# Router logits of four token tiles at once, with the tokens moving through TensorE and turned back by four transpositions

### What is the reference?

```python
def hierarchical_moe(x, w_rg, b_rg, w_re, b_re, w1, w3, w2):
    xf = x.reshape(-1, D)
    p_group = jax.nn.softmax((xf @ w_rg).astype(jnp.float32) + b_rg, axis=-1)     # 4 groups
    g_sel = jnp.argmax(p_group, axis=-1)
    e_logits = ((xf @ w_re).astype(jnp.float32) + b_re).reshape(T, N_GROUPS, EXPERTS_PER_GROUP)
    e_in = jnp.take_along_axis(e_logits, g_sel[:, None, None], axis=1)[:, 0]
    top_v, top_i = lax.top_k(e_in, TOP_K)
    ...

def _trunk(...):
    for i in range(DEPTH):
        ...                                                    # h = mixer(x), ends in o @ w_o
        x = layer_norm(ALPHA * x + h, ln_g[i, 0], ln_b[i, 0])
        f = hierarchical_moe(x, w_rg[i], b_rg[i], w_re[i], b_re[i], w1[i], w3[i], w2[i])
        x = layer_norm(ALPHA * x + f, ln_g[i, 1], ln_b[i, 1])
```

### Which lines change?

Four tiles are gathered in `x1T` (512 tokens wide) before they are routed. `route(group)` then does eight products with the router's weights standing and the 512 tokens moving, so that the logits come out as rows of logits by tokens in `ps_l`. ScalarE copies them to SBUF (`flatten`), TensorE transposes them back in four pieces (`turn_logits`), and VectorE adds the bias to four tiles in one instruction. `copy_x` no longer waits for `route` of the tile before. In the diff, names of semaphores and the list of them are left out.

```diff
+    ROUTED = 4
...
-        x1T = sb("x1T", [P, KC, P])
+        x1T = sb("x1T", [P, KC, ROUTED * P])
+        flat = sb("flat", [P, ROUTED * P])
...
-        ps_l = ps("ps_l", [P, P])
+        ps_l = ps("ps_l", [P, ROUTED * P])
...
-                def route(t):
-                    pe.wait_ge(x1T_done, 2 * t + 2)
-                    if t == 0:
+                def route(group):
+
+                    pe.wait_ge(x1T_done, 2 * ROUTED * (group + 1))
+                    if group == 0:
                         pe.wait_ge(route_loaded, 64)
                     else:
 
-                        pe.wait_ge(logits_done, t)
+                        pe.wait_ge(logits_done, group)
                     for k in range(KC):
-                        done = pe.matmul(ps_l[:], x1T[:, k, :], wr[:, k, :], start=(k == 0), stop=(k == KC - 1))
+                        done = pe.matmul(ps_l[:], wr[:, k, :], x1T[:, k, :], start=(k == 0), stop=(k == KC - 1))
+                    done.then_inc(in_rows, 1)
+
+                def turn_logits(group):
+                    pe.wait_ge(flattened, group + 1)
+                    for t in range(ROUTED):
+                        done = pe.transpose(ps_l[:, bass.ts(t, P)], flat[:, bass.ts(t, P)], ident[:])
                     done.then_inc(routed, 1)
...
                     project(t, 1)
-                    if t >= 2:
-                        route(t - 2)
+                    if t >= 2 and (t - 2) % ROUTED == 0 and t > 2:
+                        turn_logits((t - 2) // ROUTED - 1)
+                    if t >= 2 and (t - 2) % ROUTED == ROUTED - 1:
+                        route((t - 2) // ROUTED)
                 for t in range(TILES - 2, TILES):
                     turn_x(t)
-                    route(t)
+                route(TILES // ROUTED - 1)
+                turn_logits(TILES // ROUTED - 1)
...
                 def copy_x(t):
                     for h in range(2):
                         act.wait_ge(x1_turned, 2 * t + h + 1)
-                        if t:
-
-                            act.wait_ge(routed, t)
-                        act.activation(x1T[:, 4 * h:4 * h + 4, :], ps_x[:, h], ACT.Copy).then_inc(x1T_done, 1)
+                        act.activation(x1T[:, 4 * h:4 * h + 4, bass.ts(t % ROUTED, P)], ps_x[:, h], ACT.Copy
+                                       ).then_inc(x1T_done, 1)
+
+                def flatten(group):
+                    act.wait_ge(in_rows, group + 1)
+                    if group:
+
+                        act.wait_ge(routed, group)
+                    act.activation(flat[:], ps_l[:], ACT.Copy).then_inc(flattened, 1)
...
                     if t >= 2:
+                        if t > 2 and (t - 2) % ROUTED == 0:
+                            flatten((t - 2) // ROUTED - 1)
                         copy_x(t - 2)
...
                 for t in range(TILES - 2, TILES):
                     copy_x(t)
+                flatten(TILES // ROUTED - 1)
...
-                def keep_logits(t):
-                    dve.wait_ge(routed, t + 1)
-                    dve.tensor_tensor(logits[:, t], ps_l[:, 0:N_LOGITS], br[:], ALU.add).then_inc(logits_done, 1)
+                def keep_logits(group):
+                    dve.wait_ge(routed, group + 1)
+                    dve.tensor_tensor(logits[:, ROUTED * group:ROUTED * (group + 1)],
+                                      ps_l[:].rearrange("p (t n) -> p t n", t=ROUTED)[:, :, 0:N_LOGITS],
+                                      br[:].unsqueeze(1).to_broadcast([P, ROUTED, N_LOGITS]), ALU.add
+                                      ).then_inc(logits_done, 1)
...
-                    if t >= 3:
-                        keep_logits(t - 3)
+                    if t >= 2 * ROUTED and t % ROUTED == 0:
+                        keep_logits(t // ROUTED - 2)
...
-                for t in range(TILES - 2, TILES):
-                    keep_logits(t)
+                keep_logits(TILES // ROUTED - 1)
```

More of the change, by code:

```diff
@@ L1163, in merge_and_norm @@
          middle, outer, merges, o_turned, o_hi, o_lo, projected, added, halves, stepped, aggregated, var_done, guessed,
-         checked, gained, fixed, rooted, x1_done, x1_turned, x1T_done, routed, logits_done) = (sem(n) for n in (
+         checked, gained, fixed, rooted, x1_done, x1_turned, x1T_done, in_rows, flattened, routed, logits_done) = (sem(n) for n in (
              "padded", "ready", "wo_hi_done", "wo_lo_done", "lowest", "gapped", "exped", "massed", "totalled",
@@ L1167, in merge_and_norm @@
              "added", "halves", "stepped", "aggregated", "var_done", "guessed", "checked", "gained", "fixed", "rooted",
-             "x1_done", "x1_turned", "x1T_done", "routed", "logits_done"))
+             "x1_done", "x1_turned", "x1T_done", "in_rows", "flattened", "routed", "logits_done"))
         def heads(slot, g):
```

### What does the profiler show before the change?

One profiled execution on the slowest core, in us unless ns is written; L12 is line 12 of the kernel. 1 busy time (PEld: TensorE's weight loads), 2 busy tenths in 40 slices (PEclk: granted clock), 3 DMA queues, 4 the chain that ended last, 5 costly groups with the idle time before them and its releaser, 6 DMA issues. The chain is left out here.

```text
span 5921.1 us, 101032 instructions
## 1 busy us (share of the span) xinstructions
PE 5487.6 (93%) x31546; PEld 4721.1 (80%) x31547; DVE 3837.4 (65%) x6597; ACT 2870.3 (48%) x4819; POOL 1273.0 (21%) x957
## 2 busy tenths in 40 slices
PE   7999999999899979699999879998999897999997
PEld 5888788898899978578787737988999685788773
DVE  5678877778555558676766457874444555655795
ACT  3343443445477766265555314444666213645661
POOL 2010020000000000064655331200000003544583
PEclk9999999999999989899999989999999897999998
DMA  6776766667799976387887475653443426876987
GB/s 184 207 209 194 199 215 200 195 176 198 239 318 311 312 245 180 133 287 269 327 293 288 171 291 178 201 155 126 157 122 115 132 82 212 302 255 239 342 305 280
DMA packets 888282, 1309.42 MB, mean 221 GB/s; under 512 B 186014, under 2 KB 547149, under 8 KB 887948
## 3 DMA queue, kind: packets, MB, share of 16 engines
q1 hardware_dynamic: 596316, 839.10, 43.8%
q0 software_dynamic: 77168, 294.67, 14.6%
q10 hardware_dynamic: 214464, 171.31, 9.8%
HBM read 974.87 MB, written 348.87 MB: 224 GB/s over the span
## 5 line engine op out<-in xcount | busy, mean ns | idle before, releaser
L508 PE MATMUL qa_ps_out<-qa_x_hi,qa_w_hi 128*128 128x512 f32 x1344 | 533.2, 397 | 38.7 <-DVE qa_w_lo L644 22.3
L508 PE MATMUL qa_ps_out<-qa_x_hi,qa_w_lo 128*128 128x512 f32 x1344 | 528.9, 394 | 0.0
L508 PE MATMUL qa_ps_out<-qa_x_lo,qa_w_hi 128*128 128x512 f32 x1344 | 528.8, 393 | 0.0
L545 ACT ACTIVATE qa_w_hi<-qa_w_whole 128x1024 fp32r<-128x1024 f32 x180 | 191.4, 1063 | 423.0 <-DVE qa_w_whole L635 276.2
L508 PE MATMUL qa_ps_out<-qa_w_hi,qa_x_hi 128*128 128x256 f32 x1344 | 383.4, 285 | 8.4 <-DVE qa_w_lo L644 8.2
L508 PE MATMUL qa_ps_out<-qa_w_hi,qa_x_lo 128*128 128x256 f32 x1344 | 381.5, 284 | 0.0
L508 PE MATMUL qa_ps_out<-qa_w_lo,qa_x_hi 128*128 128x256 f32 x1344 | 381.4, 284 | 0.0
L1984 POOL TENSOR_TENSOR b_ex_w_lo<-b_ex_w_raw,b_ex_w_hi 128x1024 fp32r<-128x1024 f32 x128 | 348.4, 2756 | 132.7 <-ACT b_ex_w_hi L1981 130.5
L1984 POOL TENSOR_TENSOR a_ex_w_lo<-a_ex_w_raw,a_ex_w_hi 128x1024 fp32r<-128x1024 f32 x128 | 345.5, 2731 | 139.0 <-ACT a_ex_w_hi L1981 137.0
L2478 DVE CUSTOM_DVE_ANT_0 ga_minus_s<-ga_ps_s,ga_bias 128x512 f32<-128x512 f32 (+1 forms) x256 | 193.9, 758 | 266.5 <-PE ga_ps_s L2421 254.5
L1003 PE MATMUL da_ps_o<-da_v_two,da_probT 128*128 128x130 f32 x2560 | 356.0, 278 | 1.1 <-DMA da_v_two<-v 1.1
(11 more groups left out here) (442 smaller groups left out, 15774.4 us busy)
## 6 DMA issues: line engine op xcount, KB each, us to landing
a_ex_w_raw<-w SPq DMA_DIRECT2D x128, 1024.0 KB, 12.6
b_ex_w_raw<-w SPq DMA_DIRECT2D x128, 1024.0 KB, 12.6
qa_w_raw<-w_qkv_a SPq DMA_DIRECT2D x144, 512.0 KB, 5.1
a_ex_w_raw<-w POOLq DMA_DIRECT2D x66, 1024.0 KB, 9.2
b_ex_w_raw<-w POOLq DMA_DIRECT2D x66, 1024.0 KB, 8.8
da_q_cross<-qT SPq DMA_DIRECT2D x48, 1024.0 KB, 8.8
da_k_parts<-kT SPq DMA_DIRECT2D x48, 1024.0 KB, 10.0
ys<-qa_x_rows POOLq DMA_DIRECT2D x64, 512.0 KB, 4.3
```

Of the source, the lines that this page charges most:

```text
L508: done = pe.matmul(out, stationary, moving, start=(k == 0 and i == 0), stop=(k == KH - 1 and i == 2))
L545: act.activation(w_hi[:, p % W_RING], src, ACT.Copy).then_inc(w_hi_done, 1)
```

### How long did it take before?

| | before |
|---|---|
| time, median of 3 runs | 5923.65 us (5918.23 to 5925.77) |
| the profiled execution | 5922.98 us, of which the span of its instructions is 5921.1 us |
| TensorE busy, whole span | 5487.6 us, 93% |
| VectorE busy | 3837.4 us, 65% |
| ScalarE busy | 2870.3 us, 48% |
| GpSimd busy | 1273.0 us, 21% |
| mean granted TensorE clock | 0.962 of 2.4 GHz |
| `merge_and_norm`'s loop, `a_mn` | about 2226 to 2460 us of the span |
| `merge_and_norm`'s loop, `b_mn` | about 4637 to 4883 us of the span |

### Did it help?

Change in run time: +0.22%.

The changed kernel takes 5934.21 us (median of 14 runs, 5929.81 to 5945.16), the kernel before 5923.52 us in the runs beside it (14 runs, 5910.88 to 5936.01). The medians lie 10.7 us apart, a ratio of 1.0018; the ratio estimated from all these runs is 1.0022, with a 95% interval of 1.0014 to 1.0030: 8 to 18 us slower, where +9.7 us had been forecast (5933.4 us, range 5925 to 5945). It lies on the very border of what had been called "within 0.2%".

What follows compares the result with a forecast made beforehand. TensorE was taken to bound both loops, and a chain of waiting steps each stage's end. Loops +1.6 and -0.9 us, ends +4.9 and +4.1 us: +9.7 us, median 5933.4 us, range 5925 to 5945 us.

Steps and rivals of the forecast that it cites:

- within 0.2%: Whole kernel: a time change under 0.2% (11.8 us), about what measurement can't tell from no change; chance 0.58.
- The price of a group: TensorE in the loops: four tiles' products and break 6.95 us, with turning back 7.47 us, 0.31 us more than before.
- rival C: 512-wide product paced by weight loads, 0.238 us each instead of 0.429; 25 us saved, 5909 us; chance 0.04.
- VectorE's load loop: `a_mn` loop: TensorE waits for `lo` before `project(3, 0)`, `project(4, 0)` and `project(5, 0)`, together 2.5 us; none in later groups.
- Rival B: `a_mn` loop: loads stall TensorE in groups 1 and 2 too; up to 5 us, 5938 us; chance 0.15.
- The loops in sum: Both loops up to the end of `project(15, 1)`: `a_mn` +1.6 us, `b_mn` -0.9 us.
- The end of the stage: From the end of `project(15, 1)` to the last addition: +20.3 us, which is +4.9 us in `a_mn`, +4.1 in `b_mn`.
- the clock: Last `route` of each stage: 3.5 of 16 products run slow after idling, 0.42 us more each, 1.5 us.
- more than five: Sign of a wrong prediction: more than five of the last products at a stage's end are slow.
- Rival D: Cheaper stage end because the clock never falls, or loop gains without stalls; about +2 us, 5926 us; chance 0.10.
- rival A: Clock stays down through the whole last `route`: 5.3 us more per stage, +20 us, 5944 us; chance 0.15.

Runs made afterwards that it cites:

- Experiment 5: The kernel before, with 36 moving columns instead of 128 in `route`; ratio 1.0005 to the kernel before.
- experiment 1: The changed kernel plus 26 products without use between `turn_x(14)` and `turn_x(15)` to hold TensorE's clock; ratio 1.0018 to the kernel before.
- 2: The changed kernel with the last four tiles multiplied the old way, without `flatten` and `turn_logits` for them; ratio 1.0001 to the kernel before.
- 3: The changed kernel with batching alone: tokens stand, weights move, no `flatten` or `turn_logits`; ratio 1.0018 to the kernel before.
- 6: The changed kernel with ScalarE's copy of tile 14 ahead of the store of tile 15; ratio 1.0010 to the kernel before.
- 7: The changed kernel with tile 14's copy ahead of tile 15's store and 22 products without use to hold the clock; ratio 0.9995 to the kernel before.

### Why was the prediction right, point by point?

**The price of a group** was right. Products and break were forecast at 6.95 us and measured at 6.87, the turning back 0.52 and 0.44 us; a group is 7.31 us against 7.16 before. The distance taken from `sum_and_norm` held (0.429 us), and rival C fell. The Trainium skill's page "TensorE: Matmul & The Clock Gate", section "Back-to-back issue gap", has 131 ns at 512 columns; the measured 429 ns of this plain float32 product decides against it here. The reason given beside the sum, that the saved weight loads weren't what TensorE was waiting for, was only half right. Experiment 5 shows that the old product isn't paced by its columns either: with 36 of them it starts as often. What paces it is a cost of 0.112 us that comes with each pair of load and product, and the columns by themselves would be a quarter of 0.429, 0.107 us (an estimate from the 512-wide product). The two are nearly equal at 128 columns, so four times the columns with a quarter of the loads is worth 0.28 us per group and no more. The sum came out because it went by measured distances, not because the reason was known; the prediction's 107 ns of the old product is 112 from start to start, but its 1.79 us of a routing (1.70 and the break) was right.

**VectorE's load loop** in `a_mn` stalled TensorE in the first group and in no later group, as forecast, but in this profile in only two of the three iterations named: `project(3, 0)` didn't wait. Iterations of 12.99, 13.92 and 13.67 us make 1.6 us over 12.99, against the 2.5 us forecast. In the profiles of experiments 1, 2 and 3 the same three iterations lose 2.2 to 2.5 us, in those of 6 and 7 2.1 and 1.2 us, so the term varies from execution to execution and the forecast stands at its upper edge. `b_mn` had none. Rival B fell. The loops in sum: +0.2 us in `a_mn` (forecast +1.6) and -1.4 us in `b_mn` (forecast -0.9).

**The end of the stage** carries the loss, as forecast. `route(3)` starts at +10.05 us (forecast +10.0), and flatten, turning and addition take 1.65 us (1.7). The term that was mis-sized is the clock: (9.44 - 7.03) / 0.42 = 5.7 slow instructions in `a_mn` and 5.6 in `b_mn` (9.37 us), where 3.5 had been taken and 5.5 was the upper bound. Against experiment 1's 7.14 us, which like them begins behind a wait, it is 5.5 and 5.3. The prediction had named "more than five" as a sign of being wrong, and on this term it was: the total came out although the sign was met. So the ends are 21.2 and 21.1 us instead of 20.3, which is +5.8 and +4.9 us instead of +4.9 and +4.1. Rival D fell: the clock did fall. The count of slow instructions is short of rival A, in which all 16 were slow, but over two stages it is four more than taken, near the five from which it decides. The loops came out 1.9 us better than forecast and the ends 1.7 us worse; the closeness of 9.5 to 9.7 us is in part luck.

**The chances.** The ratio's interval (1.0014 to 1.0030) holds both sides of 0.2%, so it doesn't decide between "within 0.2%" (0.58) and "slower" (0.38). With the slow instructions at their upper bound the forecast would have been about 11.4 us.

**What the forecast didn't see** is that the kernel before had itself 5 to 6 us of waiting in each end. The rows were there: ScalarE's copy of tile 14 waits for `x1` of tile 15, which it doesn't need. They were read only for what would move.

### What carries over to other kernels?

Batching work behind a pipeline moves all of the last batch behind the last element: here the products of tiles 12 and 13, which had run in the loop and in the shadow of VectorE's chain, joined those of 14 and 15 behind it. That made the ends 5.8 and 4.9 us longer, 1.4 and 1.2 us of it for the flattening and turning back, while the loops gained next to nothing. Exchanging moving and standing operands pays only if it lowers the larger of two prices, that of the load and that of the columns; here they stood at 0.112 and about 0.107 us for 128 wide float32, and going 512 wide saved 0.28 us of 7.15, less than the 0.44 us of turning back. And look at the last iterations of an in-order queue by themselves: one copy queued behind a store that waits for something else was worth 5 us per stage, as much as the whole change cost.

### What did the runs show of the hardware that was not expected?

At full clock the instructions of a plain float32 product with 128 standing columns start 0.112 us apart with 128 moving columns and with 36. With 36, the clock stayed low: after 5 us of idle time, two routings and eight transpositions (2465.20 to 2474.9 in experiment 5) all ran at half speed, where with 128 columns the second routing was fast again. In this stretch TensorE was busy for 5.21 of 6.00 us, and the granted clock was 0.50:

```profile
2469.00:2475.00 6.00, 5.21 (x24) 4.67 (x22) 0.13 (x2) 1.20 (x2) 0.00 (x0) 0.50 0.00 0
```

So dropping padding from the moving operand gained nothing in the loop and cost 1.6 to 2.4 us at the end of each stage. Both stages of both kernels with 36 columns show it, in one profile each. Why the clock stayed low with the narrower products was not tested further.
